# A hybrid state-space and sparse-attention layer: reordering the dense projections around the state-space branch

### What is the reference?

```python
z = h @ w_in                         # 1024 x 5168
u, q, kv_c, kv_s, kv_w, g_nsa, g_mix = split(z)
y_ssm = s5(u)                        # 32 groups x 64 complex states, a scan over 512 tokens,
                                     # Re(C h) + D u, gelu, GLU, projection to 1024
y_nsa = nsa(q, kv_c, kv_s, kv_w, g_nsa)   # compressed keys/values by a small MLP on 31 blocks,
                                     # selected and window attention, 16 heads, projection
g1, g2 = split(sigmoid(g_mix))       # 2 x 1024 gates
h = LN(alpha*h + (g1*y_ssm + g2*y_nsa) @ w_out)
h = LN(alpha*h + cross_attention(h, mem))
h = LN(alpha*h + swiglu(h))
```

### Which lines change?

The list of blocks is put in a new order and all four sequences of instructions follow it. `u` comes first; the tiles of compressed keys (`kvc`) and two query tiles stand ahead of the operators; six query and four key tiles lie under the scan; eight gate tiles come between the outputs and the second projection, and the other eight lie among the steps of the compressed branch. The query and key tiles are now taken out of PSUM by ScalarE, as are `U1`, `UT`, `Wst`, `H` and `Ct`, which VectorE did before. The last seven steps of the scan become two rounds of wider instructions, and ScalarE waits for `o_ready` and `m7_ready` before it copies `H`. Several buffers change their places so that this order has room. The instructions after the attention are the same but for the new places of `mHi`, `mLo` and `xoHi`, `xoLo`.

```diff
-STAGES = [("gmixa", 4), ("u", 4), ("gmixe", 2), ("gmixb", 6), ("gmixc", 2), ("glu", 2), ("gmixd", 2), ("sso", 4), ("v", 4), ("kvc", 4), ("q", 8), ("k", 4), ("nsa", 8), ("wout", 8),
+STAGES = [("u", 4), ("kvc", 4), ("q", 8), ("k", 4), ("gmixa", 4), ("glu", 2), ("gmixb", 4), ("sso", 4), ("v", 4),
+          ("gmixc", 8), ("nsa", 8), ("wout", 8),
           ("xk", 8), ("xv", 8), ("xq", 8), ("xo", 8), ("fin", 2 * KF), ("fout", KF)]
...
-    Ct = at("Ct", [P, 2, NGP, GC], RX + 6 * KB)
+    Ct = at("Ct", [P, 2, NGP, GC], RG + 12 * KB)
-    kqT = at("kqT", [P, 16, T], RX)
+    kqT = at("kqT", [P, 16, T], RG)
     qT, kvcT, kT = kqT[:, 0:8, :], kqT[:, 8:12, :], kqT[:, 12:16, :]
-    gateT = kqT[0:3 * NH, 15, :]
+    gateT = G[0:3 * NH, 15, :]
...
-        TD = {"sso": 2, "kvc": 10, "q": 14, "k": 22, "nsa": 26, "wout": 34, "xk": 42, "xq": 50, "xo": 58, "fout": 66}
-        TD_END = 74
+        TA = {"kvc": 2, "q": 6, "k": 14, "gmixa": 18, "gmixb": 22, "gmixc": 26}
+        TA_END = 34
+        TD = {"sso": 2, "nsa": 10, "wout": 18, "xk": 26, "xq": 34, "xo": 42, "fout": 50}
+        GM = {"gmixa": 0, "gmixb": 4, "gmixc": 8}
...
+            def u_block(b):
+                c = BLOCKS["u"] + b
+                load(c, None, *by_k(c, rows(w_in)[:, 2 * b:2 * b + 2, C_U:C_U + 512]))
+
+            u_block(0)
...
-            sp_.wait_ge(u1_ready, 1)
-            sp_.wait_ge(o_ready, 1)
-            sp_.wait_ge(pw_ready, 1)
+            for ri, name in enumerate(("ssm_b_re", "ssm_b_im")):
+                sp_.dma_start(Bt[:, ri], I[name][0].rearrange("(g q) n c -> (q n) g c", q=2)).then_inc(b_landed, 16)
+            u_block(2)
+            u_block(3)
+            column_tiles("kvc", w_in, C_KVC)
+
+            sp_.wait_ge(u1_ready, 4)
             for half in range(2):
                 sp_.dma_start(U8[:, :, 4 * half:4 * half + 4, :], U1[half:P:2, :, :, :]).then_inc(u1_moved, 16)
+            column_tiles("q", w_in, C_Q, tiles=(0, 1, 2, 3, 4, 5))
 
             sp_.wait_ge(m_zero, 1)
             sp_.wait_ge(m7_ready, 1)
...
-            sp_.wait_ge(tile_dve, TD["q"])
+
+            sp_.wait_ge(tile_dve, TD["sso"] + 8)
...
+            for c in range(3, 6):
+                split(c)
+            act.wait_ge(w_used, BLOCKS["u"] + 4)
+            for r in range(4):
+                act.activation(U1[:, :, r, :], bank[2 + r][:, :].rearrange("p (g c) -> p g c", g=NG), ACT.Copy).then_inc(
+                    u1_ready, 1)
+            def key_tile(name, t, row, scale=None):
+                c = BLOCKS[name] + t
+                split(c + 2)
+                act.wait_ge(w_used, c + 1)
+                if scale is None:
+                    act.activation(kqT[:, row + t, :], bank[t % 2][:, :], ACT.Copy).then_inc(tile_act, 1)
+                else:
+                    act.activation(kqT[:, row + t, :], bank[t % 2][:, :], ACT.Identity, scale=scale).then_inc(tile_act, 1)
+
+            def gate_tile(name, t):
+                c = BLOCKS[name] + t
+                split(c + 2)
+                act.wait_ge(w_used, c + 1)
+                act.activation(G[:, GM[name] + t, :], bank[t % 2][:, :], ACT.Sigmoid).then_inc(tile_act, 1)
+
+            for t in range(4):
+                key_tile("kvc", t, 8)
+            for j in range(4):
+                act.wait_ge(ut_turned, j + 1)
+                act.activation(UT[:, 8 * j:8 * j + 8, :], bank[2 + j][:, :].rearrange("p (g n) -> p g n", g=8),
+                               ACT.Copy).then_inc(ut_ready, 1)
+            for t in range(2):
+                key_tile("q", t, 0, qscale[:, t:t + 1])
+            for j in range(8):
+                act.wait_ge(wst_turned, j + 1)
+                act.activation(Wst[:, j // 4, 4 * (j % 4):4 * (j % 4) + 4, :], bank[2 + j % 4][:, :].rearrange(
+                    "p (g n) -> p g n", g=4), ACT.Copy).then_inc(wst_ready, 1)
+            act.wait_ge(o_ready, 1)
+            act.wait_ge(m7_ready, 1)
+            for j in range(4):
+                act.wait_ge(s_done, j + 1)
+                act.activation(H[:, j // 2, 8 * (j % 2):8 * (j % 2) + 8, 1:NCH + 1], bank[2 + j][:, :].rearrange(
+                    "p (g n) -> p g n", g=8), ACT.Copy).then_inc(h_loaded, 1)
+            for t in range(2, 8):
+                key_tile("k", t, 12)
+
+            gate_tile("gmixa", 0)
...
+            gate_tile("gmixc", 0)
+            gate_tile("gmixc", 1)
...
             compressed_exp(0)
+            for t in range(2, 8):
+                c = BLOCKS["gmixc"] + t
+                if t < 7:
+                    split(c + 2)
+                act.wait_ge(w_used, c + 1)
+                act.activation(G[:, GM["gmixc"] + t, :], bank[t % 2][:, :], ACT.Sigmoid).then_inc(tile_act, 1)
...
+            after = [H[:, ri, :, 9:65].rearrange("p g (s i) -> p g s i", i=8)[:, :, :, 0:7] for ri in range(2)]
+            start = [H[:, ri, :, 8:57:8][:, :, :, None].to_broadcast([P, NGP, 7, 7]) for ri in range(2)]
+            decay = [ET[:, ri, 0:7, :].rearrange("p i g -> p g i")[:, :, None, :].to_broadcast([P, NGP, 7, 7]) for ri in range(2)]
+            f = [t[:, :, :, :] for t in fix]
+            for gp in range(0, NGP, 8):
+                half = slice(gp, gp + 8)
+                for t, (hr, er) in enumerate(((0, 0), (1, 1), (0, 1), (1, 0))):
+                    last = tt(f[t][:, half], start[hr][:, half], decay[er][:, half], ALU.mult)
+                link(last)
+                tt(after[0][:, half], after[0][:, half], f[0][:, half], ALU.add)
+                link(tt(after[1][:, half], after[1][:, half], f[2][:, half], ALU.add))
+                tt(after[0][:, half], after[0][:, half], f[1][:, half], ALU.subtract)
+                link(tt(after[1][:, half], after[1][:, half], f[3][:, half], ALU.add))
...
+            compressed_sums(0)
+            compressed_copy(0)
...
+            def front_tile(name, t):
+
+                pe.wait_ge(tile_act, TA[name] + t - 1)
+                dense_tile(BLOCKS[name] + t, t % 2, hHi, hLo)
...
+            for t in range(4):
+                front_tile("kvc", t)
+
+            pe.wait_ge(u1_ready, 4)
+            pe.wait_ge(u1_moved, 32)
+            for j in range(4):
+                for g in range(8 * j, 8 * j + 8):
+                    last = pe.transpose(bank[2 + j][:, NCH * (g % 8):NCH * (g % 8) + NCH],
+                                        U8[:, g, :, :].rearrange("p j c -> p (j c)"), ident[0:NCH, 0:NCH])
+                last.then_inc(ut_turned, 1)
+            for t in range(2):
+                front_tile("q", t)
 
             pe.wait_ge(pw_ready, 1)
...
-            tile_stage("gmixb", hHi, hLo, tile_act, 2 + 6)
+            for t in range(2, 8):
+                front_tile("q", t)
+            for t in range(4):
+                front_tile("k", t)
+
+            pe.wait_ge(h_loaded, 4)
             pe.wait_ge(scan_done, 1)
             pe.wait_ge(m_moved, 16 * (CH - 1))
             for q in range(4):
...
+            front_tile("gmixa", 0)
             pe.wait_ge(y_ready, 8)
...
-            tile_stage("gmixc", hHi, hLo, tile_act, 2 + 12)
+            for t in range(1, 4):
+                front_tile("gmixa", t)
...
-            tile_stage("gmixd", hHi, hLo, tile_act, 2 + 14)
+            for t in range(4):
+                front_tile("gmixb", t)
...
-            tile_stage("kvc", hHi, hLo, tile_dve, TD["kvc"])
-            pe.wait_ge(gate_sig, 1)
-            for a in range(4):
-                last = pe.transpose(bank[7][:, 3 * NH * a:3 * NH * a + 3 * NH], gateT[:, P * a:P * a + P],
-                                    ident[0:3 * NH, 0:3 * NH])
-            last.then_inc(gate_turned, 1)
-            for name in ("q", "k"):
-                tile_stage(name, hHi, hLo, tile_dve, TD[name])
-
...
+            pe.wait_ge(tile_dve, TD["sso"] + 8)
+            front_tile("gmixc", 0)
+            pe.wait_ge(w2_landed, 4 * 16)
...
+            front_tile("gmixc", 1)
...
-            pe.wait_ge(tile_dve, TD["nsa"])
             compressed_scores(0)
+            for t in range(2, 5):
+                front_tile("gmixc", t)
+            compressed_turn(0)
+            for t in range(5, 8):
+                front_tile("gmixc", t)
+            pe.wait_ge(tile_act, TA_END)
             pe.wait_ge(ks_landed, 32)
```

More of the change, by code:

```diff
@@ L157, in build @@
     dT = at("dT", [GC, NG], RX + 75 * KB + 512)
[L159 to L163, removed]
+    LP = at("LP", [P, 2, 8, NGP], RG + 24 * KB)
+    LD = at("LD", [P, 2, 8, NGP], RG + 25 * KB)
+    FP = at("FP", [P, 2, 8, NGP], RG + 26 * KB)
+    cm = [at(f"cm{i}", [P, 8, NGP], RG + 27 * KB + i * 512) for i in range(4)]
+    sp = {n: at("sp_" + n, [P, NGP], RG + 29 * KB + i * 64) for i, n in enumerate(
         ["are", "aim", "dt", "th", "er", "k", "s", "s2", "den", "nr", "fr", "fi", "a", "b", "c", "d"])}
@@ L181, in build @@
     st2 = at("st2", [P, 2, NGP, 8], RX + 66 * KB)
+    fix = [at(f"fix{i}", [P, NGP, 7, 7], RX + (67 + 3.25 * i) * KB) for i in range(4)]
     Yt = at("Yt", [NCH, 8, 512], RX + 65 * KB)
```

(129 more changed lines are left out.)

151 lines of the change are left out of this document (40 added, 111 removed).

### What did one profiled run look like?

How to read it: one execution, slowest core, us unless ns; L and a number is a source line. 1 busy time by engine, 2 the same in 40 slices (tenths; PEclk the granted TensorE clock), 3 DMA queues, 4 the chain that set the end, 5 groups by cost and what they waited for, 6 DMA issues and landing times.

```text
span 1314.0 us, 17145 instructions
## 1 busy us (share of the span) xinstructions
PE 1179.6 (90%) x6077; PEld 926.3 (70%) x6077; DVE 565.6 (43%) x1189; ACT 387.9 (30%) x693; POOL 508.4 (39%) x320
## 2 busy tenths in 40 slices
PE   4897747999999998899999799996999999999993
PEld 3796646778886565557888577583688888878883
DVE  8996950512102776665623643525422222210006
ACT  3210202311111555564314322313322222221121
POOL 5450402434411443344455452052644444434442
PEclk9987978999998899999999899997899999999997
DMA  6217306326430000002334232031233333322221
GB/s 169 66 49 100 89 1 190 97 80 145 108 96 4 1 2 1 1 1 65 96 96 128 91 118 80 0 96 32 97 96 96 96 96 96 96 80 96 96 79 64
DMA packets 158376, 101.56 MB, mean 77 GB/s; under 512 B 18344, under 2 KB 145968, under 8 KB 158192
## 3 DMA queue, kind: packets, MB, share of 16 engines
q1 hardware_dynamic: 151280, 94.02, 25.7%
q10 hardware_dynamic: 7040, 6.81, 1.7%
HBM read 93.59 MB, written 2.10 MB: 73 GB/s over the span
## 4 chain that ended last, share of the span: by engine, by line
PE 59%; issue 21%; POOL 9%; DVE 8%; ACT 1%; DMA 0%; POOLq 0%; DVEq 0%; SPq 0%
PE bank L1290 57%; POOL wlo L725 8%; PE bank L1549 2%; DVE Sr L1096 1%; POOL hLo L739 1%; DVE hF L1175 1%; POOL Sr L760 1%; DVE PTr L1125 1%; DVE Tc L786 0%; DMA xtok<-in_x 0%; DVE xc L786 0%; DVE xtok L813 0%; DVE xPT L1239 0%; DVE yLo L786 0%; ACT PTr L610 0%
## 5 line engine op out<-in xcount | busy, mean ns | idle before, releaser
L725 POOL TENSOR_TENSOR wlo<-wraw,whi 128x1024 fp32r<-128x1024 f32 x160 | 399.0, 2495 | 597.7 <-ACT whi L472 597.7
L472 ACT ACTIVATE whi<-wraw 128x1024 fp32r<-128x1024 f32 x160 | 169.5, 1059 | 557.2 <-PE bank L1290 536.3
L1290 PE MATMUL bank<-hHi,whi 128*128 128x512 f32 x736 | 291.8, 396 | 15.9 <-POOL hLo L739 10.5
L1290 PE MATMUL bank<-hHi,wlo 128*128 128x512 f32 x736 | 289.7, 394 | 0.0
L1290 PE MATMUL bank<-hLo,whi 128*128 128x512 f32 x736 | 289.5, 393 | 0.0
L1290 PEld LDWEIGHTS bank<-hHi,whi 128*128 128x128 f32 x736 | 139.7, 190 | 53.0 <-issue 11.4
L1290 PEld LDWEIGHTS bank<-hHi,wlo 128*128 128x128 f32 x736 | 139.9, 190 | 29.3
L1290 PEld LDWEIGHTS bank<-hLo,whi 128*128 128x128 f32 x736 | 140.2, 190 | 28.5
L760 POOL TENSOR_SCALAR Sr<-Sr,winv,gates 128x512 f32<-128x512 f32 (+3 forms) x128 | 77.0, 612 | 110.4 <-DVE winv L1107 110.2
L600 ACT ACTIVATE Sr<-Sr,nmax 128x512 f32<-128x512 f32 (+3 forms) x128 | 71.7, 560 | 70.1 <-DVE nmax L1096 68.7
L786 DVE TENSOR_TENSOR sF<-sg,bank 128x512 f32<-128x512 f32 x22 | 15.1, 687 | 155.4 <-PE bank L1290 155.4
(11 more groups left out here) (301 smaller groups left out, 1759.1 us busy)
## 6 DMA issues: line engine op xcount, KB each, us to landing
wraw<-in_ffn_w_in SPq DMA_DIRECT2D x88, 256.0 KB, 3.1
wraw<-in_w_in SPq DMA_DIRECT2D x80, 256.0 KB, 3.3
wraw<-in_ffn_w_out SPq DMA_DIRECT2D x44, 256.0 KB, 2.8
wraw<-in_xattn_w_kv SPq DMA_DIRECT2D x32, 256.0 KB, 3.0
w<-in_cmp_w ACTq DMA_DIRECT2D x1, 4096.0 KB, 15.6
wraw<-in_nsa_w_out SPq DMA_DIRECT2D x16, 256.0 KB, 3.9
wraw<-in_w_out SPq DMA_DIRECT2D x16, 256.0 KB, 3.0
wraw<-in_xattn_w_q SPq DMA_DIRECT2D x16, 256.0 KB, 3.0
```

The lines of the kernel that those rows point to most:

```text
L472: act.activation(whi[c % 2][:, :], wraw[c % 4][:, :], ACT.Copy).then_inc(w_hi_ready, 1)
L725: pool.tensor_tensor(wlo[c % 4][:, :], wraw[c % 4][:, :], whi[c % 2][:, :].bitcast(F32), ALU.subtract).then_inc(w_lo_ready, 1)
L1290: return pe.matmul(o, w, a, start=start, stop=stop)
```

### What were the times without the change?

| | before |
|---|---|
| median of 3 runs | 1315.1 us (1314.61 to 1321.7) |
| the profiled execution | 1315.75 us, its span 1314.0 us |
| TensorE (PE) busy | 1179.6 us (90%) |
| VectorE (DVE) busy | 565.6 us (43%) |
| ScalarE (ACT) busy | 387.9 us (30%) |
| GpSimd (POOL) busy | 508.4 us (39%) |
| chain that ended last | PE 59%, issue 21%, POOL 9%, DVE 8% |
| granted TensorE clock, mean | 0.945 of full |

### What did the forecast say?

TensorE was taken to bound the kernel's first part, idle only where the state-space branch or a weight block is late. Terms summed to minus 48 us, against 6 us of new waits, giving 1273 us, between 1257 and 1291 us.

### Did it help?

The kernel now needs 4.9% less time.

The changed kernel takes 1252.4 us (median of 4 runs, 1250.46 to 1253.54) against 1314.86 us for the kernel before: a ratio of 0.9514, 95% interval 0.9478 to 0.955. The profiled span is 1250.8 us, 63.2 us shorter. TensorE is busy for 1154.6 us (1179.6 before) and stands idle for 96.2 us (134.4 before), at a mean granted clock of 0.975 (0.945). So of the 63.2 us, 38.2 us are idle time that is gone and 25.0 us are the same 6077 matmuls done in less time.

What follows compares the result with a forecast made beforehand.

Steps and rivals of the forecast that it cites:

- 6 us of new waits: On ScalarE, which must now evict, copy and split in one order: 6 us set against the gains.
- The scan, forecast minus 23 us: End of the scan: ten query and key tiles give 54 us of cover, ending TensorE's 23.0 us wait; minus 23 us.
- the scan gets shorter besides: Within the scan's minus 23 us: VectorE's 55 us scan itself becomes shorter, in addition to the tiles' cover.
- The operators and the regrouped `u`, forecast minus 8 us: From 99.0 to 124.2 us: waits for regrouped `u` and VectorE's copies go under `kvc` tiles or to ScalarE; minus 8 us.
- the start with `u`, minus 2 us: Kernel start: beginning with `u`, whose first block needs two of eight parts of the stream; minus 2 us.
- The wait for a weight block behind gelu, forecast minus 5 us: From 196.8 to 231.0 us: blocks split ahead shorten the `wlo` wait, the 4 MB load still colliding; minus 5 us.
- The compressed branch and the start of the attention, forecast minus 10 us: Attention start, at clock 0.51: full tiles among the compressed steps keep the clock up and fill gaps; minus 10 us.
- The rival that told of starved tiles and 1325 us: ScalarE's `U1`, `Wst`, `H` copies delay splits, starving TensorE; low clock spreads into dense tiles; about 1325 us; slower 0.03.
- two terms, 15 us together: The `wlo` wait from 196.8 to 231.0 us, minus 5 us, and the attention's start, minus 10 us.

### Why was the prediction right in direction and wrong in size?

The forecast was 1273 us (1257 to 1291); the kernel took 1252.4 us, ratio 0.9514. The direction and the bound, a TensorE that stands still around the state-space branch, were right; what failed is the sum, which left out most of the price of low clock and put in 6 us of new waits that did not come. The main cause of the measured gain is that TensorE's standstills there are gone, together with the half-clock work around them: idle time ahead of the attention's first score fell from 65.6 us to 25.4 us (40 us), and in the whole kernel the same matmuls took 25.0 us less busy time at a mean clock of 0.975 instead of 0.945 (11.0 us of it ahead of that score, 7.3 us in the attention, 6.8 us behind it). With three of these standstills removed from the kernel before (scan cut short, `u` regrouped early, small loads moved to SyncE) and its old order of blocks kept, it took 1267.1 us, 47.7 us of the 62.5 us. That run leaves steps of the scan out instead of covering them with tiles, so it shows what the standstills cost and not what the new order does to them; the new order's part is read from the stretches below.

**The scan, forecast minus 23 us.** Measured 18.5 us: ten tiles now lie in the stretch instead of six and TensorE still waits 4.5 us. The step that failed here is "the scan gets shorter besides". It takes 58.2 us (105.7 to 163.9 us) where it took 55 us, because GpSimd now splits a weight block every 5.4 us up to its end, and each subtraction holds a VectorE instruction up for about 2 us; before, the last 19 us of the scan ran while GpSimd stood still. The seven old steps, put back into the changed kernel, took 25.3 us instead of the 16.4 us that they took in the kernel before. The merged rounds, at 19.6 us, are still worth having: with the old steps the wait was 10.3 us and the kernel took 1259.5 us. The Trainium skill, GPSIMD Engine Reference, Specifications, says that GpSimd's buffer interface is shared with VectorE and that instructions of VectorE with two inputs from the buffer contend with it. The trace agrees: these groups of instructions with two inputs take 3.1 to 3.5 us instead of 1.2 us under a subtraction of GpSimd.

**The operators and the regrouped `u`, forecast minus 8 us, and the start with `u`, minus 2 us.** Measured 17.6 us (98.9 to 81.3 us) from the first dense tile to the end of the operators, and 0.9 us ahead of it. These were terms that were sized too small: I counted mostly the waits of one window, and no low clock. Idle time fell by 11.0 us (13.8 to 2.8 us), of which about 5 us were early waits that the forecast did not have (4.0 us for weight blocks, 1.1 us for a copy of `Ct`), and busy time by 6.6 us. The regrouping alone, done early in the kernel before, cut the operators' stretch by 10.2 us, of which 2.7 us was work at a better clock.

**The wait for a weight block behind gelu, forecast minus 5 us.** Measured 10.9 us, and the reasons given were wrong. I expected the blocks to be split ahead once the scan's standstill was gone; with the scan cut short alone the wait stayed, at 7.0 us. I also blamed the traffic of the 4 MB load and expected it to go on colliding. In fact ScalarE stood for 11.1 us in the issue of five small loads queued behind the large one and could not split the next block. With only those five moved to SyncE and the large load left in place, the stretch shrank from 32.8 to 23.3 us. The changed kernel moves them too, which the forecast did not take in. Of the 10.9 us, 6.7 us are the wait and about 4 us busy time at a better clock.

**The compressed branch and the start of the attention, forecast minus 10 us.** Right in size: 3.0 us ahead of the first score (the small steps with no tile among them took 8.9 us; with eight tiles among them the stretch takes 49.5 us, 5.9 us beyond the tiles' 43.6 us) and 6.6 us inside the attention, which now starts at full clock (1.00 over its first 20 us, 0.58 before). With all eight tiles put ahead of the branch the clock was 0.54 over the small steps and the kernel took 1271.6 us, 19 us more than the changed kernel; 6.1 us of those 19 us is a wait that this arrangement alone has, so the 19 us are more than what the placing of the tiles is worth.

**New waits on ScalarE, forecast plus 6 us.** They hardly came: 2.0 us behind the turns of `u` and 0.8 us for a copy of `Wst`, and both are already inside the 81.3 us above. The rival that told of starved tiles and 1325 us failed: the split, the copy and the subtraction for a block (1.06, 0.58 and 2.4 us) fit under a tile of 5.45 us.

**What the forecast did not have: 5.4 us behind the attention.** The work there is the same, and TensorE is busy 6.8 us less in it. It is busy time at a higher clock (0.97 against 0.96), but the runs do not show what set it: the kernel before with three waits removed still took 700.8 us there, the one with the scan alone cut took 696.8 us, the changed kernel 695.6 us. Why the clock ends up better there stays open.

So the step that failed most is the price of low clock. Of the forecast's 48 us only two terms, 15 us together, named the clock at all; measured were 38 us of idle time and 25 us of busy time. By term the forecast of minus 42 us fell short by 8.5 us at the start and the operators, 5.9 us behind gelu, 6 us of new waits and 5.4 us behind the attention, and was 4.5 us too high at the scan.

### What carries over to other kernels?

Cut the two traces at the same events and split each difference into idle time and busy time: where the instructions are the same and the granted clock moves with it, the busy part is the clock. It was two fifths of the gain here (25.0 of 63.2 us), and with the scan cut short alone a low stretch took back 7.4 of 25 us. When dense tiles were laid over the long chain on VectorE, the chain got slower by what GpSimd did to feed those tiles, about 2 us for each block; count that before counting the cover. Small loads issued behind a large one on the queue of an engine that also computes held that engine for 10.3 us of the 15.6 us that the large load took, so issue them from an engine that has nothing else to do. And look at the single executions of an edited kernel before reading its median: when they differ by more than the edit is expected to give, the stretch in the profile decides and the median does not.

### What did the runs show of the hardware?

The clock of TensorE also fell without a standstill. In the kernel before with its scan cut short, late in the attention the clock was 0.99 from 540 to 564 us with TensorE busy for 22.8 of 24 us in small float32 matmuls and turns, the longest wait there was 0.6 us; from 564 to 570 us it was 0.83, with 5.3 of 6 us busy; and then it stood at its lower level, 0.50 (1.2 GHz), from 570 to 588 us while the engine was busy for 18.00 of 18.00 us. The attention took 7.4 us more (197.5 us instead of 190.1 us with the same 1435 matmuls on record), and the whole of it lies in the part with this stretch (60.4 us from 536.5 us on, against 53.0 us). It came in the profiles of two kernels (scan cut short; `u` regrouped early) that differ from the kernel before only ahead of the attention, and in no other profile here; what sets it off is open, and so is whether it is what divides the ten executions of the kernel with `u` regrouped early. The Trainium skill, TensorE: Matmul & The Clock Gate, A second HAM failure mode, tells of a bf16 kernel in which short idle moments between groups of matmuls let the clock swing. This trace has such moments ahead of the fall (1.2 of the 24 us from 540 to 564 us), but no run here shows that they caused it.

The issue of a transfer is not always short: 0.41 us for the 4 MB load, up to 7.8 us for one of the 64 KB loads behind it on ScalarE's queue. SyncE issued weight loads of 256 KB in 0.37 to 0.57 us while that same 4 MB load was under way. The small loads took 0.5 to 1.3 us to issue from SyncE in the changed kernel, with nothing large ahead of them.
